# A decoder block on eight cores: row totals written by the adds and squares summed by ScalarE in the second norm, with a later root and a later first attention slot

**Trace summary.** One profiled execution on the slowest core, in us unless ns is written; L12 is line 12 of the kernel. 1 busy time (PEld: TensorE's weight loads), 2 busy tenths in 40 slices (PEclk: granted clock), 3 DMA queues, 4 the chain that ended last, 5 costly groups with the idle time before them and its releaser, 6 DMA issues.

```text
span 2698.3 us, 47880 instructions; the slowest of 8 cores (2692.0 to 2698.3 us)
## 1 busy us (share of the span) xinstructions
PE 2635.3 (98%) x17632; PEld 1632.6 (61%) x17632; DVE 1528.0 (57%) x1931; ACT 749.8 (28%) x1760; POOL 558.8 (21%) x610
## 2 busy tenths in 40 slices
PE   6999999999999999999999999999999999999997
PEld 4666665664665566466756667566556646655653
DVE  1478457873454355355675773778535534543558
ACT  3655202330221122022256551143102202201212
POOL 2454200330100110010174451024111000001004
PEclk9999999999999999999999999999999999999999
DMA  9654643544543643464886657264354345335443
GB/s 165 122 87 70 132 118 63 83 92 71 99 69 55 108 73 57 79 95 75 138 219 106 92 80 179 48 109 74 85 101 78 59 75 94 69 65 95 89 76 125
DMA packets 100644, 254.17 MB, mean 94 GB/s; under 512 B 42178, under 2 KB 46402, under 8 KB 95426
## 3 DMA queue, kind: packets, MB, share of 16 engines
q0 software_dynamic: 50832, 199.95, 44.5%
q1 hardware_dynamic: 49588, 51.17, 6.6%
HBM read 425.85 MB, written 16.78 MB: 164 GB/s over the span
## 4 chain that ended last, share of the span: by engine, by line
PE 82%; issue 6%; DVE 6%; DMA 2%; ACT 2%; POOL 1%; DVEq 0%; SPq 0%; ACTq 0%; POOLq 0%
PE ps L519 45%; PE ps L690 14%; PE ps L527 11%; PE ps L656 5%; PE ps L680 5%; ACT arena L705 1%; DMA arena<-arena 1%; DVE arena L1107 1%; DVE arena L996 1%; DVE arena L1062 1%; DMA arena<-sinks 1%; DVE arena L956 1%; DMA arena<-x 1%; ACT arena L716 1%; DVE arena L911 0%
## 5 line engine op out<-in xcount | busy, mean ns | idle before, releaser
L519 PE MATMUL ps<-arena 128*128 128x342 bf16 x8448 | 1231.0, 308 | 5.2 <-ACT arena L765 3.2
L519 PEld LDWEIGHTS ps<-arena 128*128 128x128 bf16 x8448 | 816.3, 97 | 418.6 <-issue 7.2
L775 ACT ACTIVATE arena<-ps 128x342 f32<-128x342 f32 x528 | 236.5, 454 | 1171.9 <-PE ps L519 1171.6
L527 PE MATMUL ps<-arena 128*128 128x384 bf16 (+4 forms) x3168 | 481.2, 311 | 24.8 <-DMA arena<-x 21.0
L690 PE MATMUL ps<-arena 128*128 128x512 bf16 (+1 forms) x2288 | 467.4, 367 | 3.6 <-DVE arena L1107 3.6
L527 PEld LDWEIGHTS ps<-arena 128*128 128x128 bf16 x3168 | 304.0, 98 | 185.1 <-issue 44.3
L1079 DVE TENSOR_SCALAR arena<-arena 128x1024 f32<-128x1024 f32 x176 | 132.2, 751 | 459.9 <-ACT arena L775 457.4
L690 PEld LDWEIGHTS ps<-arena 128*128 128x128 bf16 x2288 | 223.5, 98 | 246.2 <-issue 7.0
L1135 POOL DMA_DIRECT2D arena<-w_up x176 | 112.9, 647 | 929.9 <-PE ps L519 572.1
L1107 DVE TENSOR_TENSOR arena<-arena,ps 128x512 f32<-128x512 f32 (+1 forms) x208 | 130.0, 641 | 219.8 <-PE ps L690 162.6
L656 PE MATMUL ps<-arena 128*128 128x256 bf16 (+3 forms) x1632 | 239.4, 308 | 0.7 <-ACT arena L765 0.5
(11 more groups left out here) (85 smaller groups left out, 1450.9 us busy)
## 6 DMA issues: line engine op xcount, KB each, us to landing
arena<-w_up POOLq DMA_DIRECT2D x176, 512.0 KB, 7.5
arena<-w_down POOLq DMA_DIRECT2D x64, 704.0 KB, 8.0
arena<-w_in POOLq DMA_DIRECT2D x68, 512.0 KB, 7.6
arena<-w_out POOLq DMA_DIRECT2D x16, 1024.0 KB, 10.5
out<-arena SPq DMA_DIRECT2D x15, 1024.0 KB, 4.0
arena<-xtm SPq DMA_DIRECT2D x6, 2048.0 KB, 35.1
arena<-ln SPq DMA_DIRECT2D x8, 1024.0 KB, 10.4
arena<-x POOLq DMA_DIRECT2D x16, 384.0 KB, 23.7
```

Of the source, the lines that this page charges most:

```text
L519: ins = pe.matmul(ps[:, b, 0:n], w[:, kc, :], src[:, kc, t0:t0 + n], start=(kc == 0), stop=(kc == KC - 1))
L527: ins = pe.matmul(ps[:, b, 0:n], w[:, kc, :], columns(u, kc, t0, n), start=(kc == 0), stop=(kc == KC - 1))
L775: act.activation(out=ubuf[:, 2 * (ch % 2) + h, t0:t0 + n], in_=ps[:, b, 0:n], func=AF.Copy).then_inc(free[b], 1)
```

**Starting point.**

- time, median of 3 runs: 2725.35 us (2700.56 to 3057.35)
- the profiled execution: 2700.18 us, its span 2698.3 us
- spans of the cores: 2692.0 to 2698.3 us
- granted TensorE clock, mean: 0.994 to 0.996
- busy: PE, DVE, ACT, POOL: 98%, 57%, 28%, 21%
- chain that ended last: PE 82%, issue 6%, DVE 6%, DMA 2%, ACT 2%, POOL 1%
- ACT scaling of a row (L743), 2640 to 2699 us: 7 of 2.002 us
- ACT root of a row (L733), same stretch: 8 of 0.294 us
- ACT table loads, same stretch: 1 of 1.283 us
- POOL bias of a row (L1180), same stretch: 7 of 4.528 us

**Reference program.**

```python
proj = jnp.einsum("bsd,de->bse", x, w_in[l])           # D = 2048
q, k, v, gate_b, gate_c, h = jnp.split(proj, split_pts, axis=-1)
attn = sliding_window_gqa(rope(q), rope(k), v, attn_sinks[l])
conv = gate_b * causal_depthwise_conv(gate_c * h, short_conv_w[l])
mix = jnp.concatenate([attn, conv], axis=-1)
x = layer_norm(DEEPNORM_ALPHA * x + mix @ w_out, ln1_g[l], ln1_b[l])
u = causal_depthwise_conv(x @ w_up, ffn_conv_w[l])     # 2 * 5632 columns
a, g = jnp.split(u, 2, axis=-1)
x = layer_norm(DEEPNORM_ALPHA * x + (jax.nn.silu(a) * g) @ w_down, ln2_g[l], ln2_b[l])

def layer_norm(x, g, b):
    mu = jnp.mean(x, axis=-1, keepdims=True)
    var = jnp.mean(jnp.square(x - mu), axis=-1, keepdims=True)
    return (x - mu) * lax.rsqrt(var + LN_EPS) * g + b
```

**Change tried.** It touches four things. In the second norm, all rows but the last one (unit 0) or the last two (unit 1) are "summed": VectorE's adds of the last quarter write their total as well, a small operation adds these to a mean, and ScalarE sums the squares of z minus the mean over the whole row, into the place of the variance; the statistics and the aggregate are left out. The gain of row r comes one row later, after that square. The bias of the last three rows of unit 0 moves from GpSimd (with ScalarE's scaling) to one VectorE operation each, behind all gains. The root of the last row of the first norm comes after ScalarE's copies of the up-projection (1, 0). In the conv mixer's order, the first attention slot comes one group of projection later, and the others are spread over what is left.

```diff
--- before.py
+++ after.py
@@ -115,6 +115,10 @@
     ident_d = din("ident", [128, 128])
     mask_d = din("masks", [4, 128, 128])
     out_d = nc.dram_tensor("out", [NU, T, D], F32, kind="ExternalOutput").ap()
+
+    PAIRS = ((0, 1), (2, 3), (4, 5), (6, 7))
+    MIXED = ((0,), (1,), (2,), (3,), (4, 5), (6, 7))
+    HALF = D // 2
 
     RX, M, H, Z, G, RING, CONST = 41216, 32832, 16384, 65536, 16384, NHS * HS, 6144
     ARENA = RX + M + H + Z + G + RING + CONST
@@ -213,7 +217,9 @@
         st = ca.get(F32, [NB + 1, D // 512, 6])
         mv = ca.get(F32, [NB + 1, 2])
         rstd = ca.get(F32, [NB + 1])
-        HALF = D // 2
+        part = ca.get(F32, [NB, len(MIXED)])
+        scaled_part = ca.get(F32, [len(MIXED)])
+        squares = view(base["G"], BF16, [D])
         eps = ca.get(F32, [1])
         kc_ = ca.get(BF16, [128])
         vc = ca.get(BF16, [128])
@@ -267,6 +273,7 @@
         divided = signal("divided")
         probT_in = [signal("probT_in%d" % i, 16) for i in range(3)]
         ln_step = signal("ln_step")
+        squared = signal("squared")
         sd_ready = signal("sd_ready")
         normed = signal("normed")
         scaled = signal("scaled")
@@ -287,9 +294,6 @@
         FT = tiles(0, MW, 342)
         ROWS = [[HALO] + list(range(NB)), list(range(NB))]
 
-        PAIRS = ((0, 1), (2, 3), (4, 5), (6, 7))
-        MIXED = ((0,), (1,), (2,), (3,), (4, 5), (6, 7))
-
         def groups(u, q=None):
 
             return PAIRS if q is not None and (q < FQ - 1 or u == NU - 1) else MIXED
@@ -342,8 +346,8 @@
                     order.append(due.pop(0))
 
             width = [(BT if kind == "B" else CT)[u][t][1] for kind, _, t in groups]
-            whole = 2 * sum(width[1:-1])
-            done = -2 * width[0]
+            whole = 2 * sum(width[2:-1])
+            done = -2 * (width[0] + width[1])
             for g, item in enumerate(groups):
                 while due and item == ("B", due[0][1], 0):
                     order.append(due.pop(0))
@@ -410,6 +414,14 @@
         def mix_rows(r):
 
             return (0, 2, 1) if r == HALO else (2 + 128 * r, 128, r + 2)
+
+        def summed(key, r):
+
+            return key[1] == 2 and r < (NB - 1 if key[0] + 1 < NU else NB - 2)
+
+        def biased(u):
+
+            return [NB - 3, NB - 2, NB - 1] if u + 1 < NU else [NB - 1]
 
         def zrow(r):
             return zh if r == HALO else z[:, r, :]
@@ -730,8 +742,13 @@
             def root(u, key, r):
                 nr = 2 if r == HALO else 128
                 act.wait_ge(ln_step.s, ln_step.at((key, r, "mv")))
-                act.activation(out=rstd[0:nr, r:r + 1], in_=mv[0:nr, r, 1:2], func=AF.Sqrt, bias=eps[0:nr, :]).then_inc(
-                    sd_ready.s, sd_ready.up((key, r)))
+                if summed(key, r):
+                    act.wait_ge(gain_in.s, gain_in.at(u))
+                    act.activation(out=squares, in_=z[:, r, :], func=AF.Square, bias=mv[:, r, 0:1], scale=-1.0, accum_out=mv[:, r, 1:2]).then_inc(
+                        squared.s, squared.up((key, r)))
+                    act.wait_ge(squared.s, squared.at((key, r)))
+                act.activation(out=rstd[0:nr, r:r + 1], in_=mv[0:nr, r, 1:2], func=AF.Sqrt, bias=eps[0:nr, :],
+                               scale=1.0 / D if summed(key, r) else 1.0).then_inc(sd_ready.s, sd_ready.up((key, r)))
 
             def scale(u, key, r):
                 nr = 2 if r == HALO else 128
@@ -849,13 +866,15 @@
                     act.wait_ge(kept.s, kept.at("x1"))
                     act.activation(out=x1T[:, :, 0:2], in_=x1c, func=AF.Copy).then_inc(x1_halo.s, x1_halo.up(u))
                 for kind, n, r in out_order(u):
-                    if kind == "wo" and n == MIXED[-1]:
+                    if kind == "wo" and n == MIXED[-1] and r != NB - 1:
                         root(u, (u, 1), r)
                     elif kind == "T":
                         row_back(u, r)
                 for kind, ch, t in up_order(u):
                     if kind == "up":
                         up(u, ch, t)
+                        if (ch, t) == (1, 0):
+                            root(u, (u, 1), NB - 1)
                     elif kind == "scale":
                         scale(u, (u, 1), t)
                     else:
@@ -874,7 +893,9 @@
                 for g, r in down_order(u, FQ - 1):
                     if g == PAIRS[-1]:
                         root(u, (u, 2), r)
-                        if u + 1 < NU or r < NB - 1:
+                        if r and summed((u, 2), r - 1) and r - 1 not in biased(u):
+                            scale(u, (u, 2), r - 1)
+                        if not summed((u, 2), r) and r not in biased(u):
                             scale(u, (u, 2), r)
 
         @block.vector
@@ -944,6 +965,12 @@
 
             def moments(u, key, r):
                 nr = 2 if r == HALO else 128
+                if summed(key, r):
+                    taken(dve, (u, "dn", FQ - 1, PAIRS[-1], r))
+                    n = len(groups(u, FQ - 1))
+                    dve.tensor_scalar(out=scaled_part[:, 0:n], in0=part[:, r, 0:n], scalar1=1.0 / D, scalar2=None, op0=ALU.mult, op1=ALU.add,
+                                      accum_out=mv[:, r, 0:1]).then_inc(ln_step.s, ln_step.up((key, r, "mv")))
+                    return
                 dve.wait_ge(ln_step.s, ln_step.at((key, r, "bn", D // 512 - 1)))
                 dve.bn_aggr(out=mv[0:nr, r, :], in_=st[0:nr, r, :, :].rearrange("p a b -> p (a b)")).then_inc(
                     ln_step.s, ln_step.up((key, r, "mv")))
@@ -953,10 +980,19 @@
                 dve.wait_ge(ln_step.s, ln_step.at((key, r, "mv")))
                 if key[1] == 2:
                     dve.wait_ge(gain_in.s, gain_in.at(u))
+                if summed(key, r):
+                    dve.wait_ge(squared.s, squared.at((key, r)))
                 dve.scalar_tensor_tensor(out=zrow(r), in0=zrow(r), scalar=mv[0:nr, r, 0:1],
                                          in1=ln_g[0:nr, :] if key[1] == 1 else gain_ps, op0=ALU.subtract, op1=ALU.mult).then_inc(scaled.s, scaled.up((key, r)))
                 dve.wait_ge(sd_ready.s, sd_ready.at((key, r)))
                 dve.reciprocal(out=rstd[0:nr, r:r + 1], in_=rstd[0:nr, r:r + 1]).then_inc(ln_step.s, ln_step.up((key, r, "rs")))
+
+            def bias(u, key, r):
+
+                dve.wait_ge(ln_step.s, ln_step.at((key, r, "rs")))
+                dve.wait_ge(scaled.s, scaled.at((key, r)))
+                dve.scalar_tensor_tensor(out=z[:, r, :], in0=z[:, r, :], scalar=rstd[:, r:r + 1], in1=ln_b, op0=ALU.mult,
+                                         op1=ALU.add).then_inc(finished.s, finished.up((u, r)))
 
             def last_row(key, r):
 
@@ -1104,15 +1140,29 @@
                                                      op0=ALU.mult, op1=ALU.add).then_inc(free[b], 1)
                         else:
                             taken(dve, (u, "dn", q - 1, PAIRS[g[0] // 2], r))
-                            dve.tensor_tensor(out=zs, in0=zs, in1=ps[:, b, 0:w], op=ALU.add).then_inc(free[b], 1)
+                            if q == FQ - 1 and summed(key, r):
+                                i = groups(u, q).index(g)
+                                dve.scalar_tensor_tensor(out=zs, in0=zs, scalar=1.0, in1=ps[:, b, 0:w], op0=ALU.mult, op1=ALU.add,
+                                                         accum_out=part[:, r, i:i + 1]).then_inc(free[b], 1)
+                            else:
+                                dve.tensor_tensor(out=zs, in0=zs, in1=ps[:, b, 0:w], op=ALU.add).then_inc(free[b], 1)
                         if q == FQ - 1:
-                            statistics(u, key, r, g, (u, "dn", q, g, r))
+                            if not summed(key, r):
+                                statistics(u, key, r, g, (u, "dn", q, g, r))
                             if g == PAIRS[-1]:
                                 moments(u, key, r)
-                                if u + 1 < NU or r < NB - 1:
+                                if u + 1 < NU and r:
+                                    gain(u, key, r - 1)
+                                if u + 1 == NU and r == NB - 2:
                                     gain(u, key, r)
-                                else:
-                                    last_row(key, r)
+                            elif g == PAIRS[-2] and u + 1 == NU and 0 < r < NB - 1:
+                                gain(u, key, r - 1)
+                if u + 1 < NU:
+                    gain(u, key, NB - 1)
+                    for r in biased(u):
+                        bias(u, key, r)
+                else:
+                    last_row(key, NB - 1)
 
         @block.gpsimd
         def _(pool):
@@ -1235,7 +1285,9 @@
                 for i in range(2):
                     pool.wait_ge(lnp_in[i].s, lnp_in[i].at((u, 2)))
                 for g, r in down_order(u, FQ - 1):
-                    if g == PAIRS[-1] and (u + 1 < NU or r < NB - 1):
```

(8 more changed lines are left out.)

**After the run.** Change in run time: -0.4%.

The kernel takes 2692.33 us (median, lowest 2686.14), against 2700.56 us for the one before in the same comparison. The ratio of their runs is 0.996, with a 95% interval of 0.9941 to 0.9979: faster by 0.4%, or about 11 us, where the two medians are 8.2 us apart. 2690 us had been forecast.

What follows compares the result with a forecast made beforehand. TensorE, busy for 98% of the span, was taken to bound the kernel. The terms 3 + 5 + 2.5 + 1 gave 11.5 us, kept as 10 for costlier adds: 2690 us, range 2681 to 2706.

Steps and rivals of the forecast that it cites:

- the end of unit 1: After TensorE's last matmul: taking the statistics from rows 0 to 5 leaves VectorE less far behind, saving 3 us.
- the border between the units: Between units 0 and 1: without statistics in seven of eight rows, most of TensorE's 7.2 us of waits go; 5 counted.
- the later root: First norm's last root, behind copies that free banks: of TensorE's 3.2 us of waits for these copies, 2.5 go.
- the later first slot: Attention slots: moving the first can remove a 2.1 us wait; squeezed slots give some back, so 1 us saved.
- adds that cost more because they write totals: Second norm's sum-writing adds on VectorE: costlier than plain ones, so the 11.5 us sum is cut to 10.
- the step to the last statistics: End of unit 1: VectorE starts its last statistics about 2.2 us behind TensorE's last matmul, instead of 5.2.
- the 9.85 us: End of unit 1: the chain that follows the start of VectorE's last statistics, 9.85 us in the kernel before.
- TensorE has free banks, so I charge nothing: Ahead of the rotary work: three rows' bias on VectorE costs it 3 x 2.35 us, but TensorE nothing.
- ScalarE's square pass: Second norm: about 2.0 us a row; with scaling and root 4.3 us against rows of 4.7 and 7.0: just enough.
- the way to 2706 us: Border: a much longer square pass or 1.28 us table loads each way delay gains; near 2706 us, no separate chance.

**Why the prediction was right in its time, and wrong in its terms.**

The forecast was 10 us less, to 2690 us; the median fell by 8.2 us to 2692.33, and the ratio says about 11. It came out near by luck, because errors in its terms cancelled. It added up 3 us for the end of unit 1, 5 for the border between the units, 2.5 for the later root and 1 for the later first slot, and took 1.5 off for adds that cost more because they write totals. On the mean core these came to 1.1, 5.5, 6.5 and nothing, and the adds took 0.67 us as before, with 0.08 us to read a total. The mean core gained 12.3 us over all executions, and the slowest, which makes the time, 9.7: the forecast had no term for the cores drifting apart.

**The main cause, the largest of the parts, is the later root of the first norm, and its term was much too small.** With only this root put back, the way from the first up-projection to the first down-projection took TensorE 160.3 and 160.0 us in the two units, as before, and 156.9 in the changed kernel: 6.5 us on the mean core. Over all executions the mean core ended 6.6 us later with the root put back, about half of the 12.3 us gained, and the kernel took 2699.4 us. The whole change to the second norm was worth 5.6 us: with the old norm and the other two edits the mean core ended that much later, and the kernel took 2696.43 us. The forecast allowed 2.5 us, from a wait row of 3.2 us. ScalarE stood in front of this root, which waits for VectorE, while the copies that TensorE needed waited behind it. The step was right, its size was not, and two things were missed. The row came from one core, and the mean of the eight was 4.4 us. And behind 10 of the 11 longer waits (2.2 to 3.1 us) TensorE ran for a while at 1.2 GHz, which cost another 1.7 us each time (granted clock 0.64 and then 0.93 in two stretches of 4 us, behind a wait of 2.54 us on core 0), 2.1 us on the mean core. The changed kernel has no such stretch at this place.

**The end of unit 1: the step to the last statistics was right, the chain behind them was not.** The forecast had VectorE 2.2 us behind TensorE at its last statistics, and it was 2.3, as taking the statistics out of six rows had promised. But it took the 9.85 us from there to the end, read on the slowest core, as fixed, and they became 12.2 on the slowest core of the changed kernel: 3 us forecast, 1.1 gained on the mean core. The last passes cost 1.28 us more, and the last store landed 4.2 us after its issue, against 3.1 on the core that the 9.85 us came from; on the mean core it took 3.8 us before and 4.3 after. With the gain of the row before it moved back, GpSimd's bias of the last row but one starts late (9.01 us for two rows, from 2672.17 to 2681.2 us) and now lies beside VectorE's own last bias passes, which took 3.76 us instead of 2.48. Only the first of the two was slowed, 2.57 us against 1.27 for the second. With that one GpSimd pass cut to 2 columns they took 2.48 us again, and the last landing came another 0.7 us earlier on the slowest core (0.4 on the mean core). The passes before them (2.47 us), which read their gain from PSUM, ran beside the same GpSimd work and were not slowed. The Trainium skill says as much in the section "Who interferes with whom" of the page "SBUF — State Buffer": a VectorE instruction with two inputs in SBUF and a GpSimd instruction that reads SBUF exclude each other, and one with at most one input there, outside the modes that use both ports, is left alone. By that rule the first of the two passes would wait for GpSimd's end at 2681.2 us, 1.5 us after VectorE came to it; the trace agrees but for 0.2 us, with 1.28 us.

**The border between the units: 5 us forecast, 5.5 measured, with one step wrong.** The last quarter of unit 0 became 4.1 us shorter and that of unit 1 1.2 us, and the head of unit 1, up to an attention slot at the same place, went from 74.4 to 74.2 us. "TensorE has free banks, so I charge nothing" for the three biases on VectorE was false: TensorE waited 1.75 us there for the rotary work behind them (6.86 us of VectorE), and with those biases cut to 2 columns the 75.9 us to the first slot became 74.0. The rest of the step gave more than was asked of it: of the 7.2 us of waits there that the forecast counted, 0.6 are left.

**The later first slot: 1 us forecast, none found in the time.** Its 2 us wait for the rotary work went, as forecast. But the waits for the masked probabilities rose from 1.2 to 3.8 us on the mean core, and as they differ by core (0.6 to 7.0 us), the slowest core keeps nothing. With the slots put back the mean core ended at 2682.9 us over all executions, against 2683.1 in the changed kernel, and the kernel took 2689.43 us, not to be told from the changed one. The attention is also where the cores drift apart: in unit 0 it took 207.7 us on the slowest core, and 202.2 on the mean. Of these 5.5 us, 3.2 are longer waits for the probabilities, and 2.1 more are stretches at the lower clock behind them (3.4 us on this core, 1.3 on the mean). The slowest core ends 5.9 us behind the mean in the changed kernel, 4.8 with the slots put back and 3.3 in the kernel before, so the late slot is a part of it at most; what else is was not shown.

**ScalarE's square pass cost TensorE nothing**, as forecast: 1.99 us and 0.19 for the sum, with a root of 0.29 and a scaling of 1.99, or about 4.3 us a row. It was just enough: in the last quarter of unit 0 VectorE's gains waited for it by 0.2 to 1.0 us in four rows, 1.9 us in all, and TensorE did not. ScalarE had one table load, 1.28 us, in the last quarter of each unit, and none between rows, so the way to 2706 us that the forecast named, a long square pass or a table load each way beside the root, did not open.

**What to carry to other kernels.**

A wait in one core's rows does not tell what removing it brings: here one of 3.2 us was worth 6.5 us, and one of 2.1 us nothing. Look at the other cores, at the granted clock behind the wait, and at the waits that the new order makes. An instruction that waits for something late, in front of copies that another engine needs, costs all that queues behind it; moving it behind them was a small edit and brought as much (6.6 us) as the whole new second norm (5.6 us). And one profiled execution can mislead by more than a small term is worth: for the order of the slots it showed 1.6 us on the mean core that thirteen executions against three do not.

**What the hardware showed that was not expected.**

Waits of TensorE of 2.2 to 3.1 us were followed, 10 times in 11, by a stretch at the lower clock that cost 1.7 us more, so such a wait cost well over its length. That was at one place of the kernel before; with the root put back there it happened behind 8 of 10 waits of 2.5 to 3.1 us and behind three of five of 2.0 to 2.2 us. The Trainium skill names the two rates of the clock, 1.2 GHz idle and 2.4 GHz busy, in "What's actually happening" of the page "TensorE: Matmul & The Clock Gate"; the trace agrees, with granted clocks of 0.64 and 0.93 in stretches of which only a part ran at the lower rate.

Two passes of VectorE with both inputs in SBUF took 3.76 us instead of 2.48 where a GpSimd pass lay beside the first of them, and two passes as wide with one input in PSUM took 2.47 us beside the same GpSimd work, as they did before.

VectorE's add that writes a total took 0.67 us for 512 columns, as the plain add did, and 0.08 us to read the total out; ScalarE's sum took 0.19 us to read out. Both are cheap beside the 0.69 us of the statistics that they replace.
